# Local attention with values as zero-padded blocks, three terms summed in PSUM, and casts moved to GpSimd

## The edit

The values stand in five blocks of 64 columns, [0, high, 0, low, 0], in a buffer for each of two heads in turn; a stationary operand of 128 columns that starts at one block or the one before puts the 64 values into the upper or the lower half of the output rows and zeros into the other. The transposed exponentials are ordered so that the two heads of one half lie together (256 columns). Three terms (high values with high, low values with high, high values with low exponentials) of both halves accumulate in 256 columns of one bank; before, all four terms were formed. VectorE multiplies that by the gate straight into the output. GpSimd clears the zero blocks once, and rounds the keys and queries of heads 1 to 3, which ScalarE did; the addresses of the buffers move.

```diff
-    C_VS = place("C_VS", 169.75, [P, 2, TT, P], F32R)
-    C_PTH, C_PTL = place("C_PTH", 177.75, [P, 2, 3, 4, P], F32R), place("C_PTL", 189.75, [P, 2, 3, 4, P], F32R)
+    C_VS = [place("C_VS0", 117.5, [P, TT, 5, HD], F32R), place("C_VS1", 169.5, [P, TT, 5, HD], F32R)]
+    C_PTH, C_PTL = place("C_PTH", 179.5, [P, 2, 3, 2, 2, P], F32R), place("C_PTL", 191.5, [P, 2, 3, 2, 2, P], F32R)
...
@@ pe_c_values
         if g:
-            pe.wait_ge(*c_added.at(g - 1))
-        for k in range(hi - lo):
-            for m, pt in enumerate((C_PTH, C_PTL)):
-                last = pe.matmul(ps[:, 6, :], C_VS[:, i % 2, lo + k, :], pt[:, g % 2, k, :, :].rearrange("p h n -> p (h n)"),
-                                 start=(k == 0 and m == 0), stop=(k == hi - lo - 1 and m == 1))
+            pe.wait_ge(*c_mixed.at(g - 1))
+        v = C_VS[i % 2][:, :, :, :].rearrange("p t b n -> p t (b n)")
+        nk = hi - lo
+        for k in range(nk):
+            for m, (c0, pt) in enumerate(((0, C_PTH), (2, C_PTH), (0, C_PTL))):
+                for e in range(2):
+                    a = HD * (c0 + 1 - e)
+                    last = pe.matmul(ps[:, 6, 0:2 * P], v[:, lo + k, a:a + P], pt[:, g % 2, k, e, :, :].rearrange("p t n -> p (t n)"),
+                                     start=(k == 0 and m == 0 and e == 0), stop=(k == nk - 1 and m == 2 and e == 1))
         last.then_inc(*c_summed.up(g))
...
-    def dve_c_add(g):
-        dve.wait_ge(*c_moved.at(g))
-        if g >= 2:
-            dve.wait_ge(*c_mixed.at(g - 2))
-        for e in range(2):
-            high, low = (x.rearrange("p (t e n) -> p e t n", t=2, e=2)[:, e]
-                         for x in (ps[0:HD, 6, :], C_OT[0:HD, :]))
-            last = dve.tensor_tensor(C_O2[g % 2][rows(e, HD), :].rearrange("p (t n) -> p t n", t=2), high, low, ALU.add)
-        last.then_inc(*c_added.up(g))
+    def dve_c_mix(g):
+        i, n = g // TT, g % TT
+        dve.wait_ge(*c_gated.at(g))
+        dve.wait_ge(*c_summed.at(g))
+        dve.tensor_tensor(mix_pair(i, n), ps[:, 6, 0:2 * P].rearrange("p (t n) -> p t n", t=2),
+                          C_G[:, g % 2, :].rearrange("p (t n) -> p t n", t=2), ALU.mult).then_inc(*c_mixed.up(g))
...
-    def act_c_move(g):
-        act.wait_ge(*c_summed.at(g))
-        act.activation(C_OT[0:HD, :], ps[HD:P, 6, :], ACT.Copy).then_inc(*c_moved.up(g))
...
@@ act_attention_c
-            if u % 2 == 0 and 4 <= u < NU + 4:
-                act_c_move((u - 4) // 2)
-            i = u // 16 + 1
-            if i < C_KV:
-                if u % 16 == 5:
-                    act_c_keys(i)
-                elif u % 16 in (7, 9):
-                    act_c_query(2 * i + (u % 16 - 7) // 2)
...
+    def pool_c_clear(b):
+        for block in (0, 2, 4):
+            c_pool_in_turn()
+            pool.memset(C_VS[b][:, :, block, :].bitcast(F32), 0.0).then_inc(*c_v_clear.up(b, block))
...
+    def pool_c_next_keys(i):
+        base = (i % 2) * HD
+        for r in range(2):
+            c_pool_in_turn()
+            pool.tensor_copy(C_KH[rows(r, HD), i, :], KC[base:base + HD, i // 2, :]).then_inc(*c_next_key.up(i, r))
+
+    def pool_c_next_query(t):
+        if t >= 4:
+            pool.wait_ge(*c_scored.at(2 * (8 * (t // 2 - 2) + 7) + t % 2, 1))
+        c_pool_in_turn()
+        pool.tensor_copy(C_QH[t % 4][:, :], QC[:, t, :]).then_inc(*c_next_query.up(t))
...
-    def pool_c_mix(g):
-        i, n = g // TT, g % TT
-        mix = mix_pair(i, n)
-        pool.wait_ge(*c_added.at(g))
-        c_pool_in_turn()
-        pool.tensor_tensor(mix, C_O2[g % 2][:, :].rearrange("p (t n) -> p t n", t=2),
-                           C_G[:, g % 2, :].rearrange("p (t n) -> p t n", t=2), ALU.mult).then_inc(*c_mixed.up(g))
...
@@ pool_attention_c
+        pool_c_clear(0)
         pool_c_values(0)
...
-            if u % 2 == 1 and 5 <= u < NU + 5:
-                pool_c_mix((u - 5) // 2)
+            if u == 5:
+                pool_c_clear(1)
...
+                elif u % 16 == 5:
+                    pool_c_next_keys(i)
                 elif u % 16 == 6:
                     pool_c_keys(i)
+                elif u % 16 in (7, 9):
+                    pool_c_next_query(2 * i + (u % 16 - 7) // 2)
```

More of the change, by code:

```diff
@@ L1540, in evict @@
                 if i == 12:
-                    act_c_keys(0)
+                    act_c_keys()
                 elif i < 15:
@@ L1614, in build @@
     C_KH, C_QL = place("C_KH", 59, [P, C_KV, SEQ], F32R), place("C_QL", 3, [P, DT, SEQ], F32R)
-    C_KL = [place(f"C_KL{i}", kb, [P, SEQ], F32R) for i, kb in enumerate((107.5, 149.75, 153.75, 157.75))]
-    C_QH = [place(f"C_QH{i}", kb, [P, SEQ], F32R) for i, kb in enumerate((51, 55, 161.75, 165.75))]
-    C_VS = place("C_VS", 169.75, [P, 2, TT, P], F32R)
-    C_PTH, C_PTL = place("C_PTH", 177.75, [P, 2, 3, 4, P], F32R), place("C_PTL", 189.75, [P, 2, 3, 4, P], F32R)
-    C_SB, C_PR = place("C_SB", 143.5, [P, 4, WIN + 1]), place("C_PR", 133.5, [P, 4, WIN + 1])
@@ L1620, in build @@
-    C_OT, C_O2 = place("C_OT", 139.53125, [P, HALF]), [place("C_O20", 141.53125, [P, 2 * P]), place("C_O21", 117.75, [P, 2 * P])]
+    C_KL = [place(f"C_KL{i}", kb, [P, SEQ], F32R) for i, kb in enumerate((107.5, 149.5, 153.5, 157.5))]
+    C_QH = [place(f"C_QH{i}", kb, [P, SEQ], F32R) for i, kb in enumerate((51, 55, 161.5, 165.5))]
+    C_VS = [place("C_VS0", 117.5, [P, TT, 5, HD], F32R), place("C_VS1", 169.5, [P, TT, 5, HD], F32R)]
+    C_PTH, C_PTL = place("C_PTH", 179.5, [P, 2, 3, 2, 2, P], F32R), place("C_PTL", 191.5, [P, 2, 3, 2, 2, P], F32R)
@@ L1621, in build @@
+    C_SB, C_PR = place("C_SB", 139.875, [P, 4, WIN + 1]), place("C_PR", 133.5, [P, 4, WIN + 1])
     AWAY, C_RID, C_G = place("AWAY", 75, [P, WIN]), place("C_RID", 76.5, [P, 2 * P]), place("C_G", 77.5, [P, 2, 2 * P])
     BF = [place("BF0", 111.5, [P, 4, WIN]), place("BF1", 127.5, [P, 4, WIN])]
-    C_RS, C_RI, C_NM = (place(n, 117.5 + 0.03125 * i, [P, 2, 4]) for i, n in enumerate(("C_RS", "C_RI", "C_NM")))
+    C_RS, C_RI, C_NM = (place(n, 139.75 + 0.03125 * i, [P, 2, 4]) for i, n in enumerate(("C_RS", "C_RI", "C_NM")))
@@ L1624, in build @@
     c_tables = signal("c_tables")
     c_scored, c_turned, c_spread, c_summed = signal("c_scored"), signal("c_turned"), signal("c_spread"), signal("c_summed")
[L1626 to L1629, removed]
+    c_biased, c_low, c_inverse, c_gated, c_mixed, c_key_low0, c_query_low0, c_sinks = signal("c_dve").steps(
+        "biased", "low", "inverse", "gated", "mixed", "key_low0", "query_low0", "sinks")
@@ L1630, in build @@
+    c_raised, c_high, c_key_high, c_query_high, c_sink = signal("c_act").steps(
+        "raised", "high", "key_high", "query_high", "sink")
     c_pool = signal("c_pool")
-    c_mixed, c_wide, c_bias, c_v_high, c_values, c_key_low, c_query_low = c_pool.steps(
-        "mixed", "wide", "bias", "v_high", "values", "key_low", "query_low")
+    c_wide, c_bias, c_v_clear, c_v_high, c_values, c_next_key, c_next_query, c_key_low, c_query_low = c_pool.steps(
+        "wide", "bias", "v_clear", "v_high", "values", "next_key", "next_query", "key_low", "query_low")
@@ L1732, in of_pair @@
         nk, p = hi - lo, u % 2
-        return (pt[:, u // 2 % 2, 0:nk, 2 * p:2 * p + 2, :].rearrange("p k h n -> p h k n"),
+        return (pt[:, u // 2 % 2, 0:nk, :, p, :].rearrange("p k h n -> p h k n"),
                 ps[:, 2 + 2 * p:4 + 2 * p, 0:nk * P].rearrange("p h (k n) -> p h k n", k=nk))
@@ L1779, in dve_attention_c, with act_c_keys @@
             if u % 2 == 1 and 5 <= u < NU + 5:
-                dve_c_add((u - 5) // 2)
-    def act_c_keys(i):
-        base = (i % 2) * HD
+                dve_c_mix((u - 5) // 2)
+    def act_c_keys():
         for r in range(2):
-            act.activation(C_KH[rows(r, HD), i, :], KC[base:base + HD, i // 2, :], ACT.Copy).then_inc(*c_key_high.up(i, r))
+            act.activation(C_KH[rows(r, HD), 0, :], KC[0:HD, 0, :], ACT.Copy).then_inc(*c_key_high.up(0, r))
     def act_c_query(t):
[L1788 to L1791, removed]
+        act.wait_ge(*vc_turned.at(1))
         act.activation(C_QH[t % 4][:, :], QC[:, t, :], ACT.Copy).then_inc(*c_query_high.up(t))
@@ L1831, in act_attention_c @@
                 act_c_high(u - 1)
-            if u % 2 == 0 and 4 <= u < NU + 4:
-                act_c_move((u - 4) // 2)
-            i = u // 16 + 1
-            if i < C_KV:
-                if u % 16 == 5:
-                    act_c_keys(i)
-                elif u % 16 in (7, 9):
-                    act_c_query(2 * i + (u % 16 - 7) // 2)
-            elif u % 16 == 5 and u < NU:
+            if u == 16 * (C_KV - 1) + 5:
                 act_high(ODD_OUT[0])
+    def pool_c_clear(b):
+        for block in (0, 2, 4):
+            c_pool_in_turn()
+            pool.memset(C_VS[b][:, :, block, :].bitcast(F32), 0.0).then_inc(*c_v_clear.up(b, block))
     def pool_c_values(i):
-        v = C_VS[:, i % 2, :, :]
+        v = C_VS[i % 2]
         if i >= 2:
@@ L1847, in pool_c_values @@
         c_pool_in_turn()
```

(10 more changed lines are left out.)

## The computation

```python
def windowed_sink_attention(q, k, v, sink, slopes):
    ...
    bias = -slopes.reshape(C_KV_HEADS, C_GROUPS)[:, :, None, None] * jnp.abs(rel).astype(jnp.float32)
    sc = jnp.einsum('bnqkgd,bnskd->bnkgqs', qb, kb).astype(jnp.float32) * scale + bias
    sc = jnp.where(valid[None, :, None, None], sc, -jnp.inf)
    ...
    m = jnp.maximum(jnp.max(sc, axis=-1, keepdims=True), sink_l)
    p = jnp.exp(sc - m)
    denom = jnp.sum(p, axis=-1, keepdims=True) + jnp.exp(sink_l - m)
    o = jnp.einsum('bnkgqs,bnskd->bnqkgd', (p / denom).astype(v.dtype), vb)
    return o.reshape(b, s, C_HEADS * HEAD_DIM)

def odd_mixer(h, w_in, sink, w_out, slopes):
    ...
    return (oc * jax.nn.silu(gc)) @ w_out
```

## The kernel as it stood

| what | value |
|---|---|
| median of 3 runs | 2418.89 us |
| the profiled execution, its span | 2413.29 us, 2412.0 us |
| PE busy in the span | 2322.6 us (96%) |
| stretch 1170 to 1215 us (45 us, inside the local attention): PE, DVE, ACT, POOL busy | 41.96, 43.18, 40.90, 17.36 us |
| granted TensorE clock in that stretch | 1.00 |

### One profiled run, no edit

The page is one execution under the profiler, slowest core; times in us unless marked ns, Lnnn a source line. Parts: engine busy times, 40 slices in busy tenths (PEclk is TensorE's granted clock), DMA queues, the critical chain, the costliest instruction groups (busy, mean ns, idle before and its releaser), DMA issues.

```text
span 2412.0 us, 31494 instructions
## 1 busy us (share of the span) xinstructions
PE 2322.6 (96%) x12074; PEld 1925.3 (80%) x12074; DVE 1394.3 (58%) x1899; ACT 1133.5 (47%) x1796; POOL 929.8 (39%) x711
## 2 busy tenths in 40 slices
PE   5999999989999999998999999999999999999998
PEld 5888789868888888876678777788877888888887
DVE  6256599768884330139973743332676666666665
ACT  5322488778883221249952474232333333333334
POOL 1112256436652212335521112122265555555551
PEclk8999999999999999999999999999999999999999
DMA  8265200010003121100021121122211111111111
GB/s 307 76 166 177 76 6 1 4 33 1 1 1 122 67 95 44 53 1 1 10 105 44 60 95 44 36 83 66 71 31 52 55 55 54 53 53 53 53 53 70
DMA packets 154089, 146.46 MB, mean 61 GB/s; under 512 B 12294, under 2 KB 141364, under 8 KB 152020
## 3 DMA queue, kind: packets, MB, share of 16 engines
q1 hardware_dynamic: 153940, 144.45, 19.2%
HBM read 123.85 MB, written 16.78 MB: 58 GB/s over the span
## 4 chain that ended last, share of the span: by engine, by line
PE 80%; ACT 6%; issue 5%; DVE 4%; POOL 2%; DMA 1%; SPq 1%; ACTq 0%; DVEq 0%; POOLq 0%
PE ps L256 37%; PE ps L2650 15%; PE ps L2667 9%; PE ps L1127 5%; PE ps L1150 4%; PE ps L1137 4%; ACT C_PR L1807 1%; PE ps L1696 1%; POOL WSL L2567 1%; ACT B_PR L1211 1%; ACT B_PTH L1205 1%; PE ps L2626 1%; ACT C_PTH L1815 1%; PE ps L1675 1%; POOL WSR L2549 1%
## 5 line engine op out<-in xcount | busy, mean ns | idle before, releaser
L243 POOL TENSOR_TENSOR WL<-WR,WH 128x1024 fp32r<-128x1024 f32 (+2 forms) x87 | 203.0, 2334 | 764.8 <-ACT WH L238 764.6
L256 PE MATMUL ps<-HH,WH 128*128 128x512 f32 (+2 forms) x1136 | 358.8, 397 | 0.0
L256 PE MATMUL ps<-HL,WH 128*128 128x512 f32 (+2 forms) x1136 | 351.7, 391 | 0.0
L256 PE MATMUL ps<-HH,WL 128*128 128x512 f32 x1104 | 341.8, 391 | 0.0
L256 PEld LDWEIGHTS ps<-HL,WH 128*128 128x128 f32 (+2 forms) x1136 | 212.1, 187 | 47.7
L256 PEld LDWEIGHTS ps<-HH,WH 128*128 128x128 f32 (+2 forms) x1136 | 208.4, 187 | 47.1 <-issue 4.1
L256 PEld LDWEIGHTS ps<-HH,WL 128*128 128x128 f32 x1104 | 208.1, 188 | 44.0
L2880 DVE TENSOR_TENSOR XF<-ps,XF 128x1024 f32<-128x1024 f32 x168 | 201.5, 1220 | 33.0 <-PE ps L2667 26.4
L2650 PE MATMUL ps<-HC,WSH 128*128 128x512 f32 x640 | 197.0, 389 | 0.0
L1163 DVE TENSOR_REDUCE NM<-ps 128x1 f32<-128x1024 f32 x128 | 156.6, 1223 | 35.9 <-PE ps L1127 34.4
L2567 POOL TENSOR_TENSOR WSL<-WSR,WSH 128x512 fp32r<-128x512 f32 x100 | 131.5, 1315 | 107.5 <-ACT WSH L2561 107.5
(11 more groups left out here) (433 smaller groups left out, 5183.0 us busy)
## 6 DMA issues: line engine op xcount, KB each, us to landing
WS<-in_w_ffn_in SPq DMA_DIRECT2D x44, 512.0 KB, 5.0
MKW<-in_ada_w SPq DMA_DIRECT2D x32, 512.0 KB, 3.9
spill<-X SPq DMA_DIRECT2D x3, 4096.0 KB, 13.6
OW<-in_w_ffn_out SPq DMA_DIRECT2D x22, 512.0 KB, 3.5
WR<-in_odd_w_in SPq DMA_DIRECT2D x19, 512.0 KB, 3.7
WR<-in_w_in SPq DMA_DIRECT2D x19, 512.0 KB, 3.7
WR<-in_even_w_in SPq DMA_DIRECT2D x17, 512.0 KB, 5.5
AWK<-in_ada_w SPq DMA_DIRECT2D x8, 1024.0 KB, 9.4
```

The lines of the kernel that those rows point to most:

```text
L243: pool.tensor_tensor(low[:, :, :], raw[:, :, :], high[:, :, :].bitcast(F32), ALU.subtract).then_inc(*w_low.up(t))
L256: last = pe.matmul(ps[0:w.out, 2 * s + h, :], wt[:, k, :], x[:, k, halves(h)], start=(k == 0 and n == 0), stop=(k == w.kt - 1 and n == len ...
```

## Timing with the edit

Run time stayed within half a per cent, up by 0.25%.

The changed kernel takes 2425.24 us, the median of 20 runs (2419.41 to 2429.66); the kernel before takes 2418.12 us beside it (20 runs, 2413.92 to 2422.13). The ratio is 1.0025, with a 95% interval of 1.0017 to 1.0033: about 6 us slower (4 to 8); the medians lie 7.1 us apart.

The account below looks back on a forecast made before the run. A loop through TensorE was taken to bound local attention: blocks go from 42.3 to about 46 us, 15 us over four, less 3 at the tail, about 12 us slower: 2430 us, 8 in 10 between 2418 and 2440.

Parts of the forecast that it names:

- The value product takes 0.7 to 0.75 us more in each interior group, 0.5 in the two edge groups of a block: TensorE in local attention: eighteen matmuls of 256 columns replace six of 512, taking at least 2.07, rather 2.15 us, against 1.39.
- The work taken off ScalarE, VectorE and GpSimd lies outside the loop: Local attention: the copy, adds, GpSimd product and casts taken away or moved are not in TensorE's loop, save short waits.
- About 46 us per block against 42.3, so 15 us over four blocks, less 3 at the tail: 12 us: Local attention, blocks of eight groups: 3.7 us more per block, less the saving after the last value product; about 12 us slower.
- the base of 40.6 us: TensorE loops of one block before the change: 6 x 5.2 + 2 x 4.7 us, said to become about 46.
- The tail gives 3 us back: End of local attention: some 2 us saved after the last value product, about 1 us more at the last but one group.
- the longer product hides in TensorE's waits, 2409 us: Local attention: only ScalarE's pace counts, a block falls from 42.3 to 40.6 us; faster by over 0.2% given 0.13.

## Review

### Why the prediction was right, and which of its terms was mis-sized

**The main cause.** In an interior group the value product grew from 1.39 us (six matmuls of 512 columns) to 2.15 us (eighteen of 256, so 1.5 times the columns), and it stands in the loop that sets the pace of the interior groups: transposes, value product, next scores, bias and low parts on VectorE, next transposes. The loop's period went from 5.21 to 5.93 us. With the third term (high values with low exponentials) left out of the changed kernel, the product fell to 1.43 us, the period to 5.22 us, a block of eight groups from 44.37 to 39.10 us and the kernel from 2425.24 to 2401.56 us: 5.28 us less value product, 5.27 us less block. That is why the kernel became slower although ScalarE, VectorE and GpSimd had less to do.

**The value product takes 0.7 to 0.75 us more in each interior group, 0.5 in the two edge groups of a block.** Right: 0.76 us more in the interior groups, and 0.48 us between 12 and 8 matmuls of the new kind at the edges. A matmul of 256 columns took 119 ns (2.15 / 18), one of 512 columns 232 ns (1.39 / 6). So 256 columns cost 116 ns in the wide matmuls and 119 ns in the narrow ones, which have a weight load for half as many columns: the columns cost, and the added weight loads show almost no time of their own. The Trainium skill, "TensorE: Matmul & The Clock Gate", section "Architectural detail: the array is 16× 32×32, not 1× 128×128", says that the engine's queue can pull weight loads ahead of matmuls in flight; the 119 ns with a load each agree with it.

**The work taken off ScalarE, VectorE and GpSimd lies outside the loop.** Right for the changed kernel. ScalarE's busy time in 45 us fell from 40.90 to 31.29, VectorE's from 43.18 to 35.61, and the kernel became slower. With the casts put back on ScalarE in the changed kernel a block still took 44.37 us, and the ratio to before was 1.0021 (1.0007 to 1.0036) against 1.0025.

**About 46 us per block against 42.3, so 15 us over four blocks, less 3 at the tail: 12 us.** This was the mis-sized sum; the kernel became about 6 us slower (4 to 8). The addition to a block was right (5.27 us measured, about 5.4 in the sum), but the block that it was added to was taken as 40.6 us (six groups at 5.2 and two at 4.7). With the new layout and only two of the three terms, so that the product has its old number of columns, a block takes 39.10 us: four of the eight groups take 5.2 us, and the four around the seam between two blocks 4.4 to 4.7. So the changed kernel's block is 44.37 us and not 46. The other side of the same reckoning: without the longer product the change would have taken 3.1 us off a block, not 1.7. The 42.3 us didn't hold for every block either. These are chain rows of the kernel before, from the seventh group of the third block to the end of the attention:

```profile
1187.27 1.63 PE ps L1696 x6
...
1227.92 1.64 PE ps L1696 x6
...
1231.21 1.18 PE ps L1696 x4
...
1237.16 8.00 PE ps L256 x34
```

And these are the same places in the changed kernel (L368 are filler matmuls, whose results nothing uses):

```profile
1196.62 2.14 PE ps L1699 x18
...
1240.99 2.17 PE ps L1699 x18
...
1243.83 1.66 PE ps L1699 x12
1245.49 3.57 PE ps L368 x32
1249.06 87.10 PE ps L256 x384
```

The last block took 40.65 us before (1187.27 to 1227.92) and 44.37 us after (1196.62 to 1240.99): 3.7 us more, where the block ahead of it grew by 2.0 and the one ahead of that by 2.1. From the first value product to the first matmul of the output projection the two traces took 167.2 and 175.4 us, so 8.2 us more, at the upper end of the 4 to 8 that were measured. Of the terms, the base of 40.6 us made the forecast too slow, by some 6 us over four blocks; the last block and the tail (next) went the other way and made up for a part of it, by chance.

**The tail gives 3 us back.** Less: from the start of the last value product but one to the first matmul of the output projection it took 9.24 us before (1227.92 to 1237.16) and 8.07 us after (1240.99 to 1249.06), 1.2 us less. The two products in it grew by 1.0 us, so the rest shrank by 2.2 us: by 1.0 us between the two products, as predicted, and after the last product from 4.77 to 3.57 us, 1.2 us instead of the predicted 2 (whose own terms, 0.60 + 0.82 + 0.74 less 0.42, make 1.7). There the changed kernel's output matmuls start when the filler of 3.57 us ends, with no wait for their operands, so a part of the shorter way stayed hidden behind it.

**On the other side: the longer product hides in TensorE's waits, 2409 us.** It did not, where the product stands in one piece. But the waits were there: with the same eighteen matmuls issued in two halves, one before and one after the next scores, the period fell to 5.46 us, and the kernel to 2410.36 us, a ratio of 0.997 (0.9953 to 0.9987) to the kernel before. Moving the product as a whole behind the next scores left it at 2421.79 us (1.0016, 1.0003 to 1.0029), because there the second scores of a group wait for VectorE's bias of the first, which frees their shared banks, and the product stood in the loop between them. Here TensorE's amount of work and the loop lie close together: 5.46 us of work in a loop of 5.93.

### What to carry to other kernels

When three engines are each over 90% busy, find the loop that their fixed orders make, and price a change by what it adds to that loop: work taken off the other engines became waiting here, while 0.72 us of matmul in the loop was paid in full. Here columns added on TensorE to save copies and adds elsewhere paid off only when half of them were issued where TensorE would wait. So cut such a long piece in halves and put these on both sides of the short one that others wait for. Take the base of such a sum over all groups of a block as they stand, edges too, and over all blocks: the addition was known to 0.1 us, the base was off by 1.5, and the last block of the kernel before was 1.7 us shorter than its neighbour.

### What was not expected of the hardware

**With the casts on GpSimd, TensorE waited and its clock fell.** Moving only the casts of keys and queries from ScalarE to GpSimd in the kernel before made it slower, 1.0019 (1.0008 to 1.003). GpSimd worked through low keys (4.85 us for two), the gate's product and a query cast before it spread the inverse sums of the exponentials; TensorE waited 2.51 us for them, its granted clock fell from 1.00 to 0.50, that is from 2.4 to 1.2 GHz, and it was back at 0.98 in the 5 us after. Stretches of that kernel (span, busy us and instructions of PE, PEld, DVE, ACT and POOL, granted clock, DMA share, GB/s):

```profile
1085.00:1090.00 5.00, 4.63 (x32) 3.16 (x30) 4.92 (x14) 4.33 (x10) 4.68 (x4) 1.00 0.00 0
1090.00:1095.00 5.00, 2.49 (x16) 1.68 (x18) 3.55 (x10) 3.50 (x9) 4.55 (x5) 0.84 0.01 2
1095.00:1100.00 5.00, 5.00 (x20) 3.52 (x18) 2.36 (x6) 2.04 (x6) 4.55 (x5) 0.50 0.00 0
1100.00:1105.00 5.00, 4.83 (x32) 3.68 (x32) 4.12 (x13) 3.29 (x8) 2.45 (x3) 0.98 0.01 3
```

Six transposes took 1.54 us there and 0.88 us at full clock. The wait and the fall of the clock are not priced apart. In the changed kernel GpSimd has no product with the gate, and it is GpSimd that waits for VectorE's inverse sums (66.7 us in 130). The Trainium skill, "TensorE: Matmul & The Clock Gate", section "What's actually happening", says that the slow clock is the default and that activity releases it; these rows agree, as the clock fell to 0.50 after TensorE's wait and returned to 0.98 while TensorE worked.

**The clock at the opening of the attention varies.** The trace of the changed kernel has a dip that the trace of before lacks; its granted clock was 1.00 from 1060 to 1072 us, that of the changed kernel 0.72:

```profile
1060.00:1072.00 12.00, 9.68 (x49) 6.95 (x47) 5.40 (x19) 7.87 (x20) 7.58 (x9) 0.72 0.00 1
```

In both, TensorE waits 0.78 us there for VectorE's maxima and then 1.54 us, while ScalarE loads its table for the exponential (1.28 us) and makes the first exponentials. From the first scores to the first value product it took 9.8 us before and 11.6 us in the changed kernel, 1.9 us more. The dip doesn't belong to the change: in the changed kernel with the casts put back on ScalarE, or with the whole product after the next scores, the trace shows the four opening transposes in 0.63 us, as before, and not in the 1.08 us of the changed kernel; and the old layout with the casts on GpSimd shows them in 1.09 us.
